# Keeping key and value rows on the chip, filling page rings early, and moving the delta mixer's sample step, in a two-layer decoder step

**Profile.** The page is one execution under the profiler, slowest core; times in us unless marked ns, Lnnn a source line. Parts: engine busy times, 40 slices in busy tenths (PEclk is TensorE's granted clock), DMA queues, the critical chain, the costliest instruction groups (busy, mean ns, idle before and its releaser), DMA issues. The chain is left out here.

```text
span 2738.1 us, 30594 instructions
## 1 busy us (share of the span) xinstructions
PE 2210.1 (81%) x9786; PEld 1328.0 (49%) x9786; DVE 1165.0 (43%) x2443; ACT 688.3 (25%) x1588; POOL 244.5 (9%) x338
## 2 busy tenths in 40 slices
PE   7999897986888855889545999866999948884688
PEld 3444565655778734466313345523644326651333
DVE  1000000866666432899501111185899936620111
ACT  2221001222333301667300111061121126640011
POOL 0000000002332200100032000030000000003200
PEclk9999999998999855899867999987999969986699
DMA  7001111100000013000089401013000030007740
GB/s 237 32 31 42 54 46 31 37 0 11 9 9 8 6 35 94 16 16 17 3 269 304 132 23 54 8 51 112 22 23 34 37 102 24 16 3 241 252 157 39
DMA packets 133286, 180.60 MB, mean 66 GB/s; under 512 B 23104, under 2 KB 103392, under 8 KB 132112
## 3 DMA queue, kind: packets, MB, share of 16 engines
q1 hardware_dynamic: 98648, 130.30, 14.4%
q10 hardware_dynamic: 24640, 25.41, 2.9%
q0 software_dynamic: 9856, 23.13, 2.6%
HBM read 152.48 MB, written 30.70 MB: 67 GB/s over the span
## 5 line engine op out<-in xcount | busy, mean ns | idle before, releaser
L538 PE MATMUL banks<-actT 128*128 128x350 f32 (+1 forms) x960 | 285.3, 460 | 12.2 <-ACTq L548 12.2
L538 PEld LDWEIGHTS banks<-actT 128*128 128x128 f32 x960 | 183.7, 192 | 113.0 <-ACTq L548 12.4
L198 PE MATMUL banks<-fr_w,actT 128*128 128x512 f32 (+1 forms) x640 | 238.3, 530 | 0.0
L474 PE MATMUL banks<-ptg_w,heads 128*128 128x512 f32 (+1 forms) x432 | 185.8, 592 | 1.7 <-ACT heads L426 1.7
L2902 DVE TENSOR_SCALAR_CACHE_REDUCE ch_hits<-c_chosen,ch_cand 128x384 bf16<-128x384 f32 (+1 forms) x186 | 175.9, 946 | 18.0 <-DVE ch_cand L2907 12.2
L198 PEld LDWEIGHTS banks<-fr_w,actT 128*128 128x128 f32 x640 | 113.6, 193 | 125.6 <-issue 125.5
L2346 PE MATMUL banks<-a_pages,actT 128*128 128x512 f32 x384 | 166.3, 593 | 0.0
L474 PEld LDWEIGHTS banks<-ptg_w,heads 128*128 128x128 f32 (+1 forms) x432 | 77.7, 180 | 109.3 <-issue 109.3
L600 PE MATMUL banks<-actT,aq_w 128*128 128x350 f32 (+1 forms) x384 | 117.3, 464 | 12.2 <-DMA aq_w<-w_in_e_dram 12.2
L1722 ACT ACTIVATE aa_prob<-aa_prob,aa_mx 128x128 f32<-128x128 f32 (+7 forms) x128 | 98.1, 767 | 77.4 <-DVE aa_mx L1823 77.4
L2346 PEld LDWEIGHTS banks<-a_pages,actT 128*128 128x128 f32 x384 | 72.3, 190 | 88.9 <-issue 88.9
(11 more groups left out here) (517 smaller groups left out, 3528.3 us busy)
## 6 DMA issues: line engine op xcount, KB each, us to landing
tok_rows<-fr_stage SPq DMA_DIRECT2D x8, 1028.0 KB, 3.9
fr_w<-w_in_e_dram SPq DMA_DIRECT2D x8, 1024.0 KB, 21.5
actT<-w_in_e_dram SPq DMA_DIRECT2D x6, 1024.0 KB, 5.4
a_pages<-cache_a_k_dram SPq DMA_DIRECT2D x48, 128.0 KB, 4.3
a_pages<-cache_a_v_dram SPq DMA_DIRECT2D x48, 128.0 KB, 4.2
a_pages<-w_out_e_dram SPq DMA_DIRECT2D x3, 2048.0 KB, 13.0
ptg_w<-w_in_o_dram SPq DMA_DIRECT2D x3, 2048.0 KB, 13.1
c_pages<-cache_c_k_dram SPq DMA_DIRECT2D x48, 128.0 KB, 3.7
```

The source lines that it names most:

```text
L198: last = nc.tensor.matmul(m.ps[:, j, 0:g[1]], m.actT[:, c, t * P:t * P + P], weights[j][:, c, :], start=(c == 0), stop=(c == KC - 1))
L474: last = nc.tensor.matmul(m.ps[0:r, j, 0:g[1]], rows[:, slot, c, 0:r], weights[j][:, c, :], start=(c == 0), stop=(c == KC - 1))
L538: last = nc.tensor.matmul(m.ps[:, NS * j + k, 0:tn], wring[:, s, c, j * P:(j + 1) * P], m.actT[:, c, t0:t0 + tn], start=(c == 0), stop=(c ...
```

**Timings so far.**

| what | value |
|---|---|
| median of three runs | 2730.76 us |
| the profiled execution | 2739.75 us, span 2738.1 us |
| TensorE matmul (PE) busy | 2210.1 us, 81% of the span |
| VectorE (DVE) busy | 1165.0 us, 43% |
| ScalarE (ACT) busy | 688.3 us, 25% |
| GpSimd (POOL) busy | 244.5 us, 9% |
| moved by DMA | 180.60 MB, mean 66 GB/s |
| mean granted clock of TensorE | 0.881 |

**Task.**

```python
def _even_sample(h, cache_k, cache_v, s_prev, conv_prev, page_table, ...):      # layer 0
    qa, ka, va, ga, qkv, gb, ab, bb = _even_project(_rmsnorm(h, norm), w_in)
    k_all = jnp.concatenate([cache_k[li, page_table].reshape(...), ka], axis=1)
    v_all = jnp.concatenate([cache_v[li, page_table].reshape(...), va], axis=1)
    ya = _a_output(_diff_attn(qa, k_all, v_all, pos_q, pos_k, lam, table), ga, subln, lam_init)
    q, k, v, g, beta, conv_new = _gdn_inputs(qkv, conv_prev, conv_w, ab, bb, a_log, dt_bias)
    s_new, ob = _gdn_chunk(s_prev, q, k, v, g, beta)          # the delta mixer: one step of each state
    yb = _gdn_output(ob, gb, norm_g)
    return h + jnp.concatenate([ya, yb], axis=-1) @ w_out, (ka, va, s_new, conv_new)

def _gdn_chunk(s0, q, k, v, g, beta):       # for one row: k is the key, s0 a 128 x 128 state per head
    rhs = beta * (v - exp(g) * (k @ s0))
    o = exp(g) * (q @ s0) + (q @ k) * rhs
    s_new = exp(g) * s0 + outer(k, rhs)
```

**Modification.**

- `store_kv` and `load_kv` are no blocks any more. A tile `kv_rows` keeps key and value rows in SBUF. In layer 0 it is fetched from DRAM while `delta_prompt` still works; in layer 1 the projection writes into it at once. Both layers store the outputs from it during tile 2 of `prompt_attention`. In layer 0 `turn_keys` turns the keys; in layer 1 this is a part of `choose`.
- `last_tile_attention` issues the loads of the first units of the page ring (`PageRing`), eight pages of each unit by SyncE and eight by GpSimd. `sample_attention` goes on with the later units.
- `delta_samples` becomes the class `DeltaSamples`, whose steps are called from layer 0's `sample_attention`.
- `index_scores` issues its pages from SyncE, ScalarE and GpSimd (6, 5 and 5 of 16), where it was SyncE and GpSimd (9 and 7).
- Several tiles are laid into memory that other tiles leave free.

```diff
@@ token_programs (layer 1: the last group, keys and values, is kept)
+                if kept is not None and j == len(groups) - 1:
+                    dst = kept[0:r, bass.ds(t, 1), :].rearrange("p o c -> p (o c)")
+                else:
+                    dst = stage[0:r, slot, starts[j]:starts[j] + groups[j][1]]
...
+    def tensor_keys(pe):
+        pe.wait_ge(act_out, n_act * (NT + 1))
+        key_tiles(nc, m).then_inc(product, 1)
+    def scalar_keys(act):
+        act.wait_ge(product, len(groups) * NT + 1)
+        for dst, bank in turned_keys(m):
+            nc.scalar.copy(dst, bank)
@@ delta_prompt, SyncE, behind the gate rows of all chunks
+                fetch_kv(sp, m, m.tok)
@@
-def delta_samples(nc, m, io):
+class DeltaSamples:
...
+    def load(self, sp):
+        sp.wait_ge(m.s_out, 16 * m.n_out)
+        sp.dma_start(self.S, io["state_b_s"][0].rearrange("b h k v -> k (b h) v")).then_inc(s["in_"], 16)
...
+    def keys(self, pe):
+        pe.wait_ge(self.s["in_"], 48)
+        self.products(B_H, self.KS).then_inc(self.s["ks_mm"], 1)
...
+    def spread(self, pe, b):
+        pe.wait_ge(self.s["diag_out"], b + 1)
...
-def load_kv(nc, m, tok, tag):
+def fetch_kv(sp, m, tok):
+    sp.wait_ge(m.kv_cleared, 1)
+    src = tok[:, TOK_K:TOK_K + 2 * KV * P]
+    sp.dma_start(m.kv_rows[:, 0:FULL, :], src[0:FULL * P].rearrange("(t p) c -> p t c", p=P)).then_inc(m.kv_in, 16)
+    sp.dma_start(m.kv_rows[0:LAST, FULL, :], src[FULL * P:T]).then_inc(m.kv_in, 16)
...
+def turn_keys(nc, m):
+            pe.wait_ge(m.kv_in, 32)
+            key_tiles(nc, m).then_inc(turned, 1)
@@ prompt_attention, SyncE
+                    if p.t == 2:
+                        store_kv(sp, m, outs)
@@
+class PageRing:
+    SP_PAGES, ACT_PAGES, POOL_PAGES = range(0, 6), range(6, 11), range(11, 16)
+    EARLY_SP, EARLY_POOL = range(0, 8), range(8, 16)
...
@@ last_tile_attention, SyncE and GpSimd, behind their other work
+                for u in range(ring.slots):
+                    ring.load_unit(sp, u, ring.EARLY_SP, ring.unit_in)
...
+                for u in range(ring.slots):
+                    ring.load_unit(pool, u, ring.EARLY_POOL, ring.pool_in)
@@ sample_attention
+    KEYS_AT, STORE_AFTER = 3, K_UNITS + RING - 1
...
+                if diff:
+                    delta.load(sp)
...
                 for u in range(RING, UNITS):
-                    load_unit(sp, u, SP_PAGES, unit_in)
+                    load_unit(sp, u, ring.SP_PAGES, ring.unit_in)
+                    if diff and u == STORE_AFTER:
+                        delta.store(sp)
...
                 for u in range(K_UNITS):
+                    if diff and u == KEYS_AT:
+                        delta.keys(pe)
+                    elif diff and u > KEYS_AT:
+                        for b in range(2 * (u - KEYS_AT - 1), 2 * (u - KEYS_AT)):
+                            delta.spread(pe, b)
...
+                if diff:
+                    delta.queries(pe)
                 pe.wait_ge(s["small_in"], 16 * n_small)
@@ index_scores
-    SP_PAGES = 9
+    SP_PAGES, ACT_PAGES = range(0, 6), range(6, 11)
+    POOL_PAGES = range(11, N_PAGES)
...
+                    for k in range(2 * n, min(2 * n + 2, len(mine))):
+                        load_page(act, *mine[k], s["pages_act"])
@@ build
-            delta_samples(nc, m, io)
...
-            load_kv(nc, m, m.tok, "kv0")
+            turn_keys(nc, m)
```

More of the change, by code:

```diff
@@ L366, in _, with token_programs @@
                 program(dve)
-def token_programs(own, nc, m, w, groups, tok, tag, two=True, rows=None):
+def token_programs(own, nc, m, w, groups, tok, tag, two=True, rows=None, kept=None):
     starts = [sum(g[1] for g in groups[:j]) for j in range(len(groups))]
@@ L390, in token_programs @@
     rows = E(nc.sbuf_tensor(f"{tag}_rows", [P, 2, KC, P], F32)) if rows is None else rows
-    stage = E(nc.sbuf_tensor(f"{tag}_stage", [P, 2, width], F32))
+    stage = E(nc.sbuf_tensor(f"{tag}_stage", [P, 2, max(b for _, b, _ in stores)], F32))
     w_in = [m.sem(f"{tag}_w_in{j}") for j in range(len(groups))]
@@ L432, in tile @@
                     act.wait_ge(stored[slot], per_tile * (turn + 1))
-                nc.scalar.activation(stage[0:r, slot, starts[j]:starts[j] + groups[j][1]],
-                                     m.ps[0:r, j, 0:groups[j][1]], ACT.Silu if groups[j][3] else ACT.Copy)\
+                if kept is not None and j == len(groups) - 1:
+                    if isinstance(t, int) and t == FULL:
+                        act.wait_ge(m.kv_cleared, 2)
+                    dst = kept[0:r, bass.ds(t, 1), :].rearrange("p o c -> p (o c)")
+                else:
+                    dst = stage[0:r, slot, starts[j]:starts[j] + groups[j][1]]
+                nc.scalar.activation(dst, m.ps[0:r, j, 0:groups[j][1]], ACT.Silu if groups[j][3] else ACT.Copy)\
                     .then_inc(act_out, 1)
@@ L479, in tensor @@
         over_tiles(pe, tile)
-    return load, store, tensor, scalar, vector
+    def tensor_keys(pe):
[5 more added lines that the diff above has]
+            nc.scalar.copy(dst, bank)
+    return load, store, tensor, scalar, tensor_keys, scalar_keys
 def project_features(nc, m, w, parts, tag, ready=None):
@@ L1351, in _ @@
                 loop(first, chunk, drain)
-def delta_samples(nc, m, io):
-    NS_ = NB * B_H
-    with ExitStack() as own:
-        E = own.enter_context
-        sb = lambda name, shape: E(nc.sbuf_tensor("ds_" + name, shape, F32))
[L1362 to L1441, removed]
-                steps.after(nc.vector.tensor_tensor(o[:], o[:], m.ps[:, 5, 0:NS_].rearrange("p (h b) -> p b h", b=NB),
-                                                    ALU.mult))
-                dve.wait_ge(s["rs_out"], 1)
-                steps.after(nc.vector.reciprocal(rs[:], rs[:]))
-                out = m.actT[:, H:H + B_H, L:T].rearrange("p h b -> p b h")
-                nc.vector.tensor_tensor(out, o[:], rs[:].rearrange("p (b h) -> p b h", h=B_H), ALU.mult)
@@ new lines, with __init__, store, products @@
+class DeltaSamples:
+    NS = NB * B_H
+    SPREAD, OUT, SUMS, KS, GATE = (4, 5), 4, 5, 6, 7
+    GATE_AT = 192
+    def __init__(self, nc, m, io, E, wide, turned):
+        sb = lambda name, shape: E(nc.sbuf_tensor("ds_" + name, shape, F32))
+        self.nc, self.m, self.io = nc, m, io
+        self.S = m.kv_rows[:].rearrange("p a b -> p (a b)")[:, 0:self.NS * P].rearrange("p (n c) -> p n c", c=P)
+        square = lambda k: wide[:, k * B_H * P:(k + 1) * B_H * P].rearrange("p (h c) -> p h c", c=P)
+        self.diag, self.ku = [square(0), square(1)], square(2)
+        self.gate = turned[0:NB, 0:B_H * P]
+        self.eg, self.t, self.u = (sb(x, [P, NB, B_H]) for x in ("eg", "t", "u"))
+        self.o, self.osq, self.rs = sb("o", [P, NB, B_H]), sb("osq", [P, self.NS]), sb("rs", [P, self.NS])
+        self.norm_g = sb("norm_g", [P, 1])
+        names = ("in_ eg_out ks_mm own_step diag_out bcast_mm scaled ku_out state_out o_mm osq_out sum_mm rs_out gate_mm "
+                 "stored")
+        self.s = {x: m.sem("ds_" + x) for x in names.split()}
+    def load(self, sp):
+        m, io, s = self.m, self.io, self.s
+        sp.wait_ge(m.s_out, 16 * m.n_out)
+        sp.dma_start(self.S, io["state_b_s"][0].rearrange("b h k v -> k (b h) v")).then_inc(s["in_"], 16)
+        sp.dma_start(self.gate, m.tok[L:T, TOK_R:TOK_R + 512]).then_inc(s["in_"], 16)
+        with self.nc.allow_non_contiguous_dma(reason="a gain vector onto partitions"):
+            sp.dma_start(self.norm_g[:], io["norm_b"].rearrange("o p -> p o")).then_inc(s["in_"], 16)
+    def store(self, sp):
+        sp.wait_ge(self.s["state_out"], NB)
+        sp.dma_start(self.io["sb_s"][0].rearrange("b h k v -> k (b h) v"), self.S).then_inc(self.s["stored"], 16)
+    def products(self, feature, bank):
+        for n in range(self.NS):
+            last = self.nc.tensor.matmul(self.m.ps[:, bank, n:n + 1], self.S[:, n, :],
+                                         self.m.mix_s[:, feature + n % B_H, n // B_H:n // B_H + 1], start=True,
+                                         stop=True)
+        return last
+    def keys(self, pe):
+        pe.wait_ge(self.s["in_"], 48)
+        self.products(B_H, self.KS).then_inc(self.s["ks_mm"], 1)
+        for h in range(B_H):
+            at = self.GATE_AT + h * NB
+            last = self.nc.tensor.transpose(self.m.ps[:, self.GATE, at:at + NB], self.gate[:, h * P:(h + 1) * P],
+                                            self.m.ident[0:NB, 0:NB])
+        last.then_inc(self.s["gate_mm"], 1)
+    def spread(self, pe, b):
+        pe.wait_ge(self.s["diag_out"], b + 1)
+        if b >= 2:
+            pe.wait_ge(self.s["ku_out"], b - 1)
+        self.nc.tensor.matmul(self.m.ps[:, self.SPREAD[b % 2], :].rearrange("p (h c) -> p h c", h=B_H), self.m.ones[:],
+                              self.diag[b % 2], start=True, stop=True).then_inc(self.s["bcast_mm"], 1)
+    def queries(self, pe):
+        pe.wait_ge(self.s["state_out"], NB)
```

(177 more changed lines are left out.)

184 lines of the change are left out of this document (72 added, 112 removed).

**Estimate beforehand.** TensorE was taken to set the end, in barrier-separated stages, so its idle time was summed: 83 + 26 + 17 - 13 - 8 = 105 us less, giving 2626 us, expected between 2590 and 2665 us.

**Outcome.** New time over old: 0.9454, so faster.

The changed kernel takes 2580.81 us, the median of four runs (2576.91 to 2584.1); in the same four rounds the kernel before took 2730.31 us. The ratio is 0.9454, with a 95% interval from 0.9432 to 0.9476: 149.5 us less. The profiled execution took 2584.1 us with a span of 2582.4 us (before 2739.75 and 2738.1), at a mean granted clock of 0.910 (before 0.881). 176.30 MB moved by DMA, 4.30 MB less.

The account below looks back on a forecast made before the run.

Parts of the forecast that it names:

- 83 us from the mixer's last product to the turning of the keys: Layer 0: 87.7 us on the samples' block, loads and key reloading shrinks to about 5 us; 83 us less.
- A charge of 8 us on the indexer: Layer 1's indexer: SyncE's issues fall from 72 to 48, but ScalarE's 40 go between pacing ReLUs; 8 us more.
- A net charge of 13 us on layer 0's sample attention: Some 44 us of samples' products meet 37.6 us of page waits, which the pre-filled ring also shortens; 13 us more.
- 26 us from layer 1's rows kept on chip: Layer 1: the keys' 22.0 us wait becomes 1 to 2 us, next block's loads some 6 us sooner; 26 us less.
- 17 us from layer 1's filled ring: Layer 1's sample attention: pre-filling three units takes the 11.7 us first wait and more from 37.3 us; 17 us less.
- The strongest way to a slower kernel: Serial step, delayed ring, indexer stretched 40 us, blocks held open: must cost over 125 us, about 2750 us; slower 0.03.

**Why the prediction was right in direction and too small.**

The kernel was forecast at 2626 us, 105 us less, and took 2580.81, 149.5 us less (155.7 between the two profiled executions, which the numbers below are read from). The main cause of the gain is that layer 0's sample step of the delta mixer no longer has a stage of its own and that the page rings are filled ahead: with the step put back into its own block alone the kernel took 2631.64 us (50.8 more), and without the early fill 2628.72 us (47.9 more, a part of it due to that kernel's own order of loads on SyncE). Smaller parts: issuing the indexer's pages from three queues instead of two (12.7 us when undone), key and value rows of layer 1 kept on chip (16.7 us, or 13.5 against the kernel before on the same chip), layer 0's rows fetched while the mixer still works (8.2 us). The forecast fell short mainly by two terms, the indexer and layer 0's sample attention: 39 of the 50 us that the sum missed.

- **83 us from the mixer's last product to the turning of the keys: right.** The step was moved away and the rows were fetched early, which was to leave some 5 us. The stretch fell from 92.1 us to 6.1, by 86.0.
- **A charge of 8 us on the indexer: the step that failed most, by 22 us.** The prediction took the ReLUs for what paces the stage. So it charged ScalarE's 40 new issues to the stage and put the 24 issues that SyncE loses at nothing. The charge had the right size: from its first ReLU to its last before the page scores, the chain grew by 8.6 us, from 67.9. But the stage did not end with that chain; this path was wrong. Before, SyncE needed 90.64 us for its 72 issues, and TensorE's last scores waited 24.03 us for the last page. With 48 issues SyncE needs 58.98 us and that wait is 2.14 us, now for a ReLU, so the stage shrank by 14.1 us. With the pages on two queues again the wait was 23.34 us and the kernel 12.7 us slower. The issues on ScalarE do hold its ReLUs up: two of them start at 1704.21 us, 0.60 us before the ReLUs ahead of them end, and the next ReLU starts at 1705.99 us, 0.11 us after they are over. The Trainium skill, "Perfetto Trace Analysis", section "DVE / Act Engine Instruction (TENSOR_ADD, Activation, etc)", has ScalarE's sequencer ready for the next instruction as soon as an activation is pushed into the wait queue; the issue that starts beside a running ReLU at 1704.21 us agrees.
- **A net charge of 13 us on layer 0's sample attention: off by 17 us.** The prediction let the step's 44 us of products fall in part into the 37.6 us of waits for key pages, and counted nothing for a higher granted clock. The stage became 4.0 us shorter instead. The ring filled ahead brought 21.3 us (118.7 to 97.4, without the step), and the step took 17.3 us of that back (114.8), against 62.7 us as a block of its own. The term that was mis-sized is the price of the products: the step's large groups took 32.2 us where they took 44.2, and the 128 key products 19.2 where they took 27.5, together 20.3 us less. The granted clock was 0.50 over the step and 0.65 over the key products before, and 0.73 over both together after. In that stretch a shorter product counts, as TensorE hardly waits there: with the step it was busy 54.91 of 58.87 us and waited for no page. This is read from the windows view, of the key products before, without the step (the kernel with the step in its own block) and with it (the changed kernel); the columns are the window, its length, busy us of TensorE, its weight loads, VectorE, ScalarE and GpSimd, granted clock, DMA share and GB/s:

```profile
1390.91:1447.53 56.62, 31.08 (x174) 8.22 (x174) 0.92 (x1) 0.00 (x0) 26.62 (x49) 0.65 1.04 336
```

```profile
1348.85:1389.93 41.08, 25.51 (x174) 6.75 (x174) 0.55 (x1) 0.00 (x0) 17.15 (x32) 0.74 0.90 290
```

```profile
1288.10:1346.97 58.87, 54.91 (x322) 33.25 (x322) 21.75 (x36) 0.00 (x0) 21.85 (x40) 0.73 1.00 312
```

  The step lengthens this stretch by 17.8 us, its whole price; the rest of the stage is 0.5 us shorter with it. Without the step TensorE waited 15.6 us for pages there, so about half of the step's products fell into waits and the other half was paid. The step also adds transfers: the stage moves 32.5 MB with it and 27.2 without, of which the state's load and store are 4.2 MB, and the DMA engines are busy throughout this stretch as well (share 1.00). What these transfers would cost by themselves is open, and so is the share of the clock: no run took either away alone.
- **26 us from layer 1's rows kept on chip: 20.4 came.** The sum took all but 1 to 2 us of the wait for the rows, and 6 us for loads that no longer stand behind the output copies. Of the 22.0 us wait for the rows, 11.5 us were not the transfer but the threshold search on VectorE, which ended at 2196.8 us while TensorE's last product had ended at 2185.3. That search still has to end before the next block, so the wait moved on: the next block's first product waits 18.7 us, where it waited 15.9. From the search's end to that product it was 30.8 us before (2196.8 to 2227.6) and is 6.7 us after (2085.9 to 2092.7), 24.1 us less; from the indexer's end to the search's end it is 3.6 us more (313.5 to 317.1).
- **17 us from layer 1's filled ring: 22.4 came.** Waits for key pages fell from 37.3 us to 19.3, and the longest from 11.7 to 7.5. The size was too small, the mechanism right.
- **Not in the sum: 8.8 us before the mixer's end.** Half of it, 4.4 us, is the first product of the mixer's projection, which waited 10.67 us before and 6.28 after, where a storing block ahead of it is gone; it waited 6.27 to 6.29 us in all five variants, none of which put that block back. From that product to the mixer's last the changed kernel took 5.6 us less (680.8 to 675.2), while up to that wait it was 1.1 us later. No run explains the 5.6 us.

The misses, 22 + 17 + 9 + 5 + 3 - 6, are 50 us: the difference between the forecast 105 us and the 155.7 us by which the two profiled spans differ. The strongest way to a slower kernel, the step running serially, holding the ring back, and early pages holding the block ahead open, hardly happened in the changed kernel: between the key products the step's longest wait was 1.03 us, and SyncE's last early page was issued 2.1 us after that block's last product. The part of it that concerns the state's load is real: without the early fill that load held SyncE's next issue for 10.87 us, and TensorE stood 23.26 us.

**What to carry to other kernels.**

Before charging a stage for added issues, find what ends it: where a page is the last to come and a queue has issued at 1.2 us each without a gap, issues on a third engine are a gain, even on one that works in that stage. Here the ReLUs' chain grew by 8.6 us, and before the change it had ended 22 us ahead of the last scores. A step with short work and long waits costs less inside a stage whose engine waits for transfers (17.3 us against 62.7 here) if its own loads do not stand ahead of that stage's transfers in the queue; price it there by its products, as long as they take in the filled stretch, less the waits that they fall into. A wait put down to a transfer may hide another engine's work behind it; subtract that before counting the wait as gained.

**What was not expected of the hardware.**

- **Issues on ScalarE cost its activations less than their own time.** The 40 issues between the ReLUs took 30.3 us and made the chain 8.6 us longer, while 24 issues fewer made SyncE's share 31.7 us shorter. Before, the ReLUs had waited for VectorE (0.25 us ahead of the one at 1807.45 us, 0.2 to 0.8 us ahead of most), which worked 39.45 us at a stretch on their results; with the issues VectorE waits for the ReLUs instead. An issue of a page took 1.23 to 1.26 us of SyncE in either kernel (58.98 / 48, 90.64 / 72). The Trainium skill, "Trainium Kernel Development and Optimization", section "Key Constraints", says that issuing from several engines only saves the sequencer's issue time, since the same 16 DMA engines do the work. The trace agrees on the issue time: one issue cost SyncE as much as before, and the stage was shorter because the queue had fewer.
- **A large load holds the issue behind it.** Right behind the samples' state (2.1 MB in runs of 512 bytes) SyncE's next issue, 16 KB of gate rows, took 5.45 us in the kernel before, 5.48 in the changed kernel and 5.42 where the step had its own block, while a load of 32 KB from the same tensor, issued later in the stage, took 0.29 us. Without the early fill it took 10.87 us. There ScalarE and GpSimd were issuing key pages meanwhile; that this doubled it is not shown, and no run left the state's load out.
- **The granted clock is part of a step's price.** Alone, in the kernel before, the samples' step had a granted clock of 0.50 (the lower level, 1.2 GHz) over 76 us, as the first windows row below shows, and its two groups of 64 products of one column took 13.81 and 13.82 us. Between key products, in the changed kernel, it was 0.73 on average (second row), so at both levels, and they took 10.77 and 11.66 us. A unit of key products took 3.64 us at 1307.88 us, where the granted clock was 0.50, and 1.92 us at 1324.29 us, where it was 1.00.

```profile
969.00:1045.00 76.00, 45.85 (x154) 32.95 (x154) 21.91 (x38) 1.36 (x5) 0.00 (x0) 0.50 0.21 58
```

```profile
1288.00:1347.00 59.00, 54.91 (x322) 33.26 (x322) 21.82 (x37) 0.00 (x0) 21.85 (x40) 0.73 1.00 312
```
